# Reordered work on ScalarE and VectorE, moved modulation columns and output transposes, direct squares on TensorE, and four output transfers in a two-block transformer kernel

**Trace summary.** The page is one execution under the profiler, slowest core; times in us unless marked ns, Lnnn a source line. Parts: engine busy times, 40 slices in busy tenths (PEclk is TensorE's granted clock), DMA queues, the critical chain, the costliest instruction groups (busy, mean ns, idle before and its releaser), DMA issues.

```text
span 2383.7 us, 30540 instructions
## 1 busy us (share of the span) xinstructions
PE 2306.4 (97%) x11035; PEld 1833.9 (77%) x11035; DVE 1458.0 (61%) x2166; ACT 1183.4 (50%) x1621; POOL 552.8 (23%) x230
## 2 busy tenths in 40 slices
PE   7999999999999999999999999999979999999998
PEld 5766777788787667688888888888857788888786
DVE  5367674611162576678889888888887562244332
ACT  4244342222332344377787777777754742333333
POOL 4212323544422211210000000000022344423342
PEclk9999999999989999999999999999998999999999
DMA  8211238823333111379999999999961233322231
GB/s 228 54 45 45 73 105 246 274 80 95 108 113 90 51 46 44 136 301 356 375 389 389 373 369 386 387 384 362 376 242 58 80 99 97 88 71 71 63 97 62
DMA packets 321672, 435.51 MB, mean 183 GB/s; under 512 B 15088, under 2 KB 259232, under 8 KB 321568
## 3 DMA queue, kind: packets, MB, share of 16 engines
q1 hardware_dynamic: 301932, 402.58, 48.5%
q10 hardware_dynamic: 17332, 23.17, 3.1%
q0 software_dynamic: 2304, 8.39, 0.9%
HBM read 409.97 MB, written 22.02 MB: 181 GB/s over the span
## 4 chain that ended last, share of the span: by engine, by line
PE 86%; DVE 6%; DMA 4%; ACT 2%; issue 1%; SPq 0%; ACTq 0%; DVEq 0%
PE bank L838 20%; PE bank L1275 19%; PE bank L842 10%; PE bank L1286 9%; PE bank L1454 6%; PE bank L1151 5%; DMA mod_raw<-in_w_mod_dram 2%; PE bank L1126 2%; PE bank L1187 2%; PE bank L1168 2%; DVE mod_sum L2237 1%; PE bank L1294 1%; PE bank L1034 1%; PE bank L879 1%; PE bank L883 1%
## 5 line engine op out<-in xcount | busy, mean ns | idle before, releaser
L778 POOL TENSOR_TENSOR rest<-raw,head 128x1024 fp32r<-128x1024 f32 (+1 forms) x210 | 530.0, 2529 | 1055.3 <-ACT head L1581 1023.5
L2525 DVE TENSOR_TENSOR rest_m<-raw_m,head_m 128x1408 fp32r<-128x1408 f32 (+1 forms) x405 | 576.1, 1456 | 84.5 <-ACT head_m L1651 80.0
L1651 ACT ACTIVATE head_m<-raw_m 128x1408 fp32r<-128x1408 f32 (+1 forms) x405 | 495.1, 1251 | 106.4 <-DMA raw_m<-in_moe_wu_dram 37.4
L1581 ACT ACTIVATE head<-raw 128x1024 fp32r<-128x1024 f32 (+1 forms) x210 | 226.0, 1077 | 259.6 <-PE bank L842 181.7
L838 PE MATMUL bank<-HH,head 128*128 128x512 f32 x760 | 308.4, 406 | 10.6 <-DVE Q L2301 5.6
L838 PE MATMUL bank<-HL,head 128*128 128x512 f32 x760 | 301.9, 397 | 0.0
L1275 PE MATMUL bank<-head_m,XH 128*128 128x512 f32 x720 | 277.1, 385 | 2.3 <-DVE rest_m L2525 1.6
L1275 PE MATMUL bank<-head_m,XL 128*128 128x512 f32 x720 | 270.4, 375 | 0.0
L1275 PE MATMUL bank<-rest_m,XH 128*128 128x512 f32 x720 | 270.3, 375 | 0.0
L842 PE MATMUL bank<-HH,rest 128*128 128x512 f32 x760 | 192.7, 395 | 0.0
L838 PEld LDWEIGHTS bank<-HH,head 128*128 128x128 f32 x760 | 143.8, 189 | 51.9 <-issue 13.6
(11 more groups left out here) (457 smaller groups left out, 3860.7 us busy)
## 6 DMA issues: line engine op xcount, KB each, us to landing
raw_m<-in_moe_wg_dram SPq DMA_DIRECT2D x120, 704.0 KB, 8.1
raw_m<-in_moe_wu_dram SPq DMA_DIRECT2D x120, 704.0 KB, 7.1
raw_m<-in_moe_wd_dram SPq DMA_DIRECT2D x165, 512.0 KB, 5.0
raw<-in_w_in_dram SPq DMA_DIRECT2D x110, 512.0 KB, 4.0
raw<-in_w_o_dram SPq DMA_DIRECT2D x24, 512.0 KB, 4.0
mod_raw<-in_w_mod_dram ACTq DMA_DIRECT2D x12, 1024.0 KB, 6.5
raw<-in_ffn_wg_dram SPq DMA_DIRECT2D x22, 512.0 KB, 3.8
raw<-in_ffn_wu_dram SPq DMA_DIRECT2D x22, 512.0 KB, 3.9
```

The source lines that it names most:

```text
L778: pool.tensor_tensor(rest[slot][:, 0:kt, :], raw[slot][:, 0:kt, :], head[slot][:, 0:kt, :], ALU.subtract).then_inc(weights_split, 1)
L1581: act.activation(head[slot][:, 0:kt, :], raw[slot][:, 0:kt, :], ACT.Copy).then_inc(head_done, 1)
L1651: act.activation(head_m[at_ % HEADS_M][:, 0:w], raw_m[at_ % RAWS][:, 0:w], ACT.Copy) \
L2525: dve.tensor_tensor(rest_m[at_ % RAWS][:, 0:w], raw_m[at_ % RAWS][:, 0:w], head_m[at_ % HEADS_M][:, 0:w], ALU.subtract).then_inc(gran_spli ...
```

**Old kernel.**

- time, median of 3 runs: 2378.3 us (2377.86 to 2378.34)
- the profiled execution: its own time, its span: 2385.51 us, 2383.7 us
- TensorE busy, matmuls: 2306.4 us (97%), 11035
- VectorE, ScalarE, GpSimd busy: 61%, 50%, 23%
- mean granted TensorE clock: 0.981
- chain that ended last: TensorE 86%, VectorE 6%, DMA 4%, ScalarE 2%, issue 1%

**Computes.**

```python
def first_block(x, ...):                      # 2 layers
    h = layer_norm(x, ln_in_g, ln_in_b)
    for l in range(2):
        m = hybrid_mixer(h, ...)              # compressed, selected and windowed attention, short convolution
        h = layer_norm(ALPHA * h + m, ln1_g[l], ln1_b[l])
        f = swiglu(h, ...) if l == 0 else moe_swiglu(h, ...)      # top 2 of 8 experts
        h = layer_norm(ALPHA * h + f, ln2_g[l], ln2_b[l])
    return h

def second_block(x, c, ...):
    shift, scale, gate = jnp.split(silu(c) @ w_mod + b_mod, 3, axis=-1)      # the modulation
    h = rms_norm(x, g_norm) * (1.0 + scale) + shift
    x_rnn, z_rnn, q, k, v, z_attn, g_r, g_a = jnp.split(h @ w_in, IN_SPLITS, axis=-1)
    ...                                                     # gated recurrence, dilated attention
    merged = jax.nn.sigmoid(g_r + bg_r) * y_rnn + jax.nn.sigmoid(g_a + bg_a) * y_attn
    x = x + gate * (merged @ w_o)
    return rms_norm(x, g_final)
```

**Patch.** On ScalarE, the last expert slot's rows are copied out ahead of three weight heads; ScalarE and no longer VectorE copies the transposed values V, and TensorE waits for them only after its first scores; the sigmoids of the first two gates stand ahead of the copy of the last-but-one attention step, and one weight head behind the loop. On VectorE, the first query tile of layer 1 is taken ahead of the copies that wait for transferred keys; three small fills stand elsewhere; in the last stage each sum of squares stands ahead of the next tile's residual. TensorE does 12 of the 24 modulation columns between the down tiles of the dense part, and 12 instead of 24 in the norm behind it. The first four squares of the second block's row norm go to TensorE one by one, only the last four as two sums of pairs, and the third weight rest of that stage waits on GpSimd for both sums. The transposes of the output begin one tile later, the eighth square of the final norm goes to TensorE directly, and the output leaves in four transfers of whole rows instead of eight of half rows.

```diff
             for t in range(ST):
-                for b, ready in enumerate((y_left, y_right)):
-                    sp.wait_ge(ready, t + 1)
-                    sp.dma_start(out[0, t * P:(t + 1) * P, b * S:(b + 1) * S], y_tok[:, t, b * S:(b + 1) * S]) \
-                      .then_inc(y_out, 16)
+                sp.wait_ge(y_left, t + 1)
+                sp.wait_ge(y_right, t + 1)
+                sp.dma_start(out[0, t * P:(t + 1) * P, :], y_tok[:, t, :]).then_inc(y_out, 16)
...
@@ gpsimd
             pool.wait_ge(norm_T, KT)
-            run(BASE_2, N_ALL - BASE_2)
+            split(BASE_2, BASE_2 % RING, KT)
+            split(BASE_2 + 1, (BASE_2 + 1) % RING, KT)
+            pool.wait_ge(lsq_added, 3 * (KT - 1) + KT // 4)
+            run(BASE_2 + 2, N_ALL - BASE_2 - 2)
...
@@ tensor, row_statistics                     (N_SUMS = KT // 2 + KT // 4)
-                for j in range(KT // 2):
-                    pe.wait_ge(lsq_added, 3 * (KT - 1) + j + 1)
+                for j in range(N_SUMS):
+                    if j < KT // 2:
+                        pe.wait_ge(lsq_ready, 3 * KT + j + 1)
+                        place = j
+                    else:
+                        pe.wait_ge(lsq_added, 3 * (KT - 1) + j - KT // 2 + 1)
+                        place = 2 * (j - KT // 2)
...
@@ tensor, attention
-                pe.wait_ge(vg_ready, 3 * (l + 1))
...
                 scores(0)
+                pe.wait_ge(vg_ready, 3 * (l + 1))
                 compressed_turn(0)
...
@@ tensor, ffn
                         if last and j == 2:
                             norm_shift(2, BASE_MIX[1] - KT)
+                        if last and 3 <= j < 6:
+                            mod_columns(4 * (j - 3), 4 * (j - 2))
...
-                norm_statistics(2, (lambda: mod_columns(0, 7), lambda: mod_columns(7, 11),
-                                    lambda: mod_columns(11, N_MOD)))
+                norm_statistics(2, (lambda: mod_columns(12, 19), None, lambda: mod_columns(19, N_MOD)))
...
@@ tensor, the last stage
-                if k >= 1:
-                    pe.wait_ge(hg_ready, k)
+                for j in (0, 1) if k == 2 else (k - 1,) if k >= 3 else ():
+                    pe.wait_ge(hg_ready, j + 1)
                     for t in range(2):
-                        final_turn(t, k - 1, 3 + 2 * t + (k - 1) // 4)
+                        final_turn(t, j, 3 + 2 * t + j // 4)
...
+            taken(pe, B2_O + KT - 1)
+            pe.wait_ge(fsq_used, KT - 2)
+            for t in range(ST):
+                pe.matmul(bank[late[2]][:, t:t + 1], rstd[:, t * P:(t + 1) * P], mean_w[:, 0:1], start=(t == 0), stop=False)
+            pe.wait_ge(lsq_ready, 5 * KT)
+            for t in range(ST):
+                last = pe.matmul(bank[late[2]][:, t:t + 1], sq[:, (KT - 1) % 2, t * P:(t + 1) * P], mean_w[:, 0:1],
+                                 start=False, stop=(t == ST - 1))
+            last.then_inc(fsum_done, 1)
             pe.wait_ge(hg_ready, KT)
...
@@ scalar, squares
                     if i >= 4:
-                        act.wait_ge(sq_used, (i - 2) // 2)
+                        act.wait_ge(sq_used, i - 3)
...
@@ scalar, last_iteration of the experts
                     act.wait_ge(mix_ready, 2)
+                    slot_rows(s, s % 2, g0 + last - 1)
                     for k in range(3):
                         make_head(B2_X + k)
-                    slot_rows(s, s % 2, g0 + last - 1)
...
@@ scalar, mixer
                 values(1)
+                for b in range(2):
+                    act.wait_ge(vg_T, 3 * l + b + 2)
+                    act.activation(V[:, b, :, :], bank[5 + b][:, :].rearrange("p (t n) -> p t n", n=P), ACT.Copy) \
+                       .then_inc(vg_ready, 1)
...
@@ scalar, attention2
-                    turned(s)
-                    if i == 0 and h >= 1:
-                        head_out(h - 1)
-                    if last and i < 3:
-                        make_head(B2_GATE[i] + 3)
                     if last and i == 2:
                         act.wait_ge(tile_done, B2_GATE[1] + 1)
                         gate_in(0)
                         gate_in(1)
+                    turned(s)
+                    if i == 0 and h >= 1:
+                        head_out(h - 1)
+                    if last and i < 2:
+                        make_head(B2_GATE[i] + 3)
+                make_head(B2_GATE[2] + 3)
                 gate_in(2)
...
@@ vector, mixer
+                if l == 1:
+                    query_taken(0)
                 dve.wait_ge(dup_c, 64 * (l + 1))
...
-                for t in range(4):
-                    n = n0 + M_Q + t
-                    dve.wait_ge(tile_done, n + 1)
-                    take(dve.tensor_scalar(Q[:, t, :], bank[n % RING][:, :], SCALE1, None, ALU.mult), n)
+                for t in range(l, 4):
+                    query_taken(t)
...
@@ vector, attention
-                for b in range(2):
-                    dve.wait_ge(vg_T, 3 * l + b + 2)
-                    dve.tensor_copy(V[:, b, :, :], bank[5 + b][:, :].rearrange("p (t n) -> p t n", n=P)) \
-                       .then_inc(vg_ready, 1)
...
@@ vector, row norm of the second block
-                    if i in (3, 5):
-                        pair_added((i - 3) // 2)
-                pair_added(2)
-                pair_added(3)
+                pair_added(0)
+                pair_added(1)
...
@@ vector, the last stage
             for k in range(KT):
                 n = B2_O + k
+                if k >= 2:
+                    squared(k - 1)
                 dve.wait_ge(tile_done, n + 1)
                 take(dve.scalar_tensor_tensor(out=H[:, k, :], in0=bank[n % RING][:, :],
...
-                if k >= 2:
-                    squared(k - 1)
-            squared(KT - 1)
```

More of the change, by code:

```diff
@@ L195 @@
 FILL = 6
+N_SUMS = KT // 2 + KT // 4
 HALF_TURN = [(i + ROT // 2) % ROT for i in range(ROT)]
@@ L764, in _ @@
             for t in range(ST):
-                for b, ready in enumerate((y_left, y_right)):
-                    sp.wait_ge(ready, t + 1)
-                    sp.dma_start(out[0, t * P:(t + 1) * P, b * S:(b + 1) * S], y_tok[:, t, b * S:(b + 1) * S]) \
-                      .then_inc(y_out, 16)
-            sp.wait_ge(y_out, 16 * 2 * ST)
+                sp.wait_ge(y_left, t + 1)
+                sp.wait_ge(y_right, t + 1)
+                sp.dma_start(out[0, t * P:(t + 1) * P, :], y_tok[:, t, :]).then_inc(y_out, 16)
+            sp.wait_ge(y_out, 16 * ST)
         @block.gpsimd
@@ L943, in row_statistics @@
                 pe.wait_ge(h_taken, 1)
-                for j in range(KT // 2):
-                    pe.wait_ge(lsq_added, 3 * (KT - 1) + j + 1)
+                for j in range(N_SUMS):
[5 more added lines that the diff above has]
+                        place = 2 * (j - KT // 2)
                     for t in range(ST):
-                        last = pe.matmul(bank[4][:, t:t + 1], sq_ring[2 * j % 4][:, t * P:(t + 1) * P], mean_w[:, 0:1],
-                                         start=(j == 0 and t == 0), stop=(j == KT // 2 - 1 and t == ST - 1))
+                        last = pe.matmul(bank[4][:, t:t + 1], sq_ring[place][:, t * P:(t + 1) * P], mean_w[:, 0:1],
+                                         start=(j == 0 and t == 0), stop=(j == N_SUMS - 1 and t == ST - 1))
                     last.then_inc(sq_used, 1)
@@ L1544, in _ @@
                 final_turn(t, KT - 1, 4 + 2 * t)
[L1545 to L1551, removed]
+            final_turn(2, KT - 1, late[1]).then_inc(fsum_done, 1)
             pe.wait_ge(lstd_ready, 5)
@@ L1597, in squares @@
                     if i >= 4:
-                        act.wait_ge(sq_used, (i - 2) // 2)
+                        act.wait_ge(sq_used, i - 3)
                     act.activation(sq_ring[i % 4], H[:, k, :], ACT.Square).then_inc(lsq_ready, 1)
             def root():
-                act.wait_ge(sq_used, KT // 2)
+                act.wait_ge(sq_used, N_SUMS)
                 act.activation(nst[:, 1, :], bank[4][:, 0:ST], ACT.Sqrt, bias=eps[:, 1:2]).then_inc(lstd_ready, 1)
@@ L2116, in _ @@
             act.wait_ge(frs_ready, 1)
+            act.wait_ge(fsum_done, 2)
             late = [(B2_O + j) % RING for j in (5, 6, 7)]
@@ L2287, in mixer, with query_taken @@
                     step(dve.tensor_copy(A2[:, kv, 2, 0:CMP_PAIRS], par[:, c:c + CMP_PAIRS]))
+                def query_taken(t):
+                    n = n0 + M_Q + t
+                    dve.wait_ge(tile_done, n + 1)
+                    take(dve.tensor_scalar(Q[:, t, :], bank[n % RING][:, :], SCALE1, None, ALU.mult), n)
+                if l == 1:
+                    query_taken(0)
                 dve.wait_ge(dup_c, 64 * (l + 1))
@@ L2326, in attention @@
                 n0 = BASE_MIX[l] + 11
+                step(dve.memset(shade[:, 0:S - P], 0.0))
+                step(dve.tensor_copy(shade[:, S - P:S], causal))
                 dve.wait_ge(cs_done, l + 1)
@@ L2348, in attention @@
```

(15 more changed lines are left out.)

**Outcome.** New time over old: 0.9891, so faster.

| | before | after |
|---|---|---|
| time, median of 4 runs each | 2378.32 us (2377.86 to 2379.84) | 2353.71 us (2353.26 to 2356.5) |
| ratio, 95% interval | | 0.9891 (0.9878 to 0.9904): 25.9 us, 22.8 to 29.0 |
| span of the profiled execution | 2383.7 us | 2352.1 us |
| TensorE busy | 2306.4 us | 2294.8 us |
| mean granted TensorE clock, profiled execution | 0.981 | 0.988 |

The kernel is 24.6 us faster by the medians, against 19.8 us forecast. 2353.71 us lies at the very lower end of the range of 2353.5 to 2365.0 us, and the ratio, taken from the 2378.3 us of before, gives 2352.4 us, just outside it. The profiled execution of the kernel before was 7 us above its own median, so the two spans differ by 31.6 us, which is more than the change is worth.

The account below looks back on a forecast made before the run. TensorE, busy for 97% of the span, was taken as the bound, so only its waits and ill-timed work could be won. Eight terms summed to 19.2 us; with 0.6 us more, the forecast was 2358.5 us, between 2353.5 and 2365.0.

Parts of the forecast that it names:

- TensorE's waits bound these stages, and the edits take them away: Waits for expert rows, layer 1's Q, V, PT and H: removing them wins 4.1, 2.4, 3.2, 2.6 and 2.1 us.
- I take 0.6 us of it: Behind removed waits of 2 us or more, slow matmul starts may go too; 0.6 us counted, as new short waits may come.
- The prediction's price: After waits of 2 us or more, some eight matmuls start 0.43 us apart instead of 0.23: 1.5 us at a time.
- The expert rows alone: Expert rows copied ahead of three heads on ScalarE: TensorE's wait of 5.7 us loses about 4.1 us.
- Modulation columns: Twelve columns moved between down tiles cost 2.8 us there and clear 5.1 us from the norm; 2.7 us won after pacing.
- Direct squares: Second block's row norm: only 0.5 us won, since TensorE makes six sums of 1.8 us where it made four.
- The end: Final norm and output: an add of 0.61 us, and scaling plus three transposes, about 1.0 us, leave the path; 1.6 us.
- Four transfers: Output: four transfers move the same bytes as before, so they were given no gain.
- The strongest way to the other side: Relieved stages wait for something else, inserted columns cost 2.8 to 5.1 us, transfers start late: 2384 us; slower given 0.02.

**Why the prediction was right in direction and too small.**

The main cause of the measured gain of 24.6 us (ratio 0.9891, 0.9878 to 0.9904): short operations on ScalarE and VectorE no longer stand ahead of what TensorE waits for. The order edits alone, without the modulation columns, the direct squares and the last stage's sums and transfers, made the kernel 20.2 us faster (ratio 0.9915, 0.9900 to 0.9931; 18.6 us by the medians), where the waits that they take away add up to 15.0 us at most by its trace. The rest is put down to the clock: TensorE, idle for a shorter time, runs more of the matmuls behind at its full clock. Its share is the less certain one.

- **TensorE's waits bound these stages, and the edits take them away** (forecast: 4.1, 2.4, 3.2, 2.6 and 2.1 us for the expert rows, layer 1's query Q, the values V of both layers, the transposed attention weights PT and the third output tile, which waits for H). Right. TensorE's wait for the rows fell from 5.7 to 1.2 us, for V from 3.6 to 0.5, for PT from 2.6 to 0.7, for Q by 2.4, and the wait of 2.1 us for H went. With these edits alone the matmuls behind began 4.2 (rows), 2.6 (Q), 1.9 twice (V, two layers), 1.9 (PT) and 2.5 us (third output tile) sooner, 15.0 us in all, of which about 1 us comes back right behind. PT was taken too large by 0.7 us: ScalarE's copy now waits for TensorE's transposes, and TensorE 0.7 us for the copy.
- **"I take 0.6 us of it"**, of the clock that comes back where a wait goes. This is the step that failed, by its size: the order edits gave 20.2 us for 15.0 us of waits, so that 5.2 us are left (1.4 to 8.8 by the interval), where 0.6 us was counted. That it is the clock rests on the mean granted clock, which rose from 0.9821 (52 runs of the kernel before) to 0.9853 with the order edits (6 runs) and 0.988 in the kernel after; at the 1.6 us per 0.001 that the runs of the kernel before show, the first step is worth 5.1 us, an estimate. The prediction's price, 1.5 us for each time that eight matmuls start 0.43 us apart, was right for the third output tile and too small for the expert rows, where seven passes at 0.85 us instead of 0.43 cost 2.7 us. It then supposed that new short waits would bring most of it back. They did so only in part: with 20 matmuls that nobody reads put into the wait for the rows, and no wait removed, the stage was 3.2 us shorter, 1.5 us were given back in the next 20 us, and the kernel took 2.9 us less (0 to 5.5).
- **The expert rows alone** were worth 6.4 us (3.8 to 8.8) against 4.1 forecast.
- **Modulation columns: 2.8 us in, 5.1 us out, 2.7 us in all.** As forecast, as far as the runs can tell: alone they gave 2.9 us (ratio 0.9988, 0.9976 to 1.0000), an interval that begins at 0; the down tiles ended 2.6 us later. In the traces the stage gained more, 3.3 us in the kernel after, as the stretch at the half clock was shorter too; but in a kernel with the squares' edit alone the same stage was 1.6 us shorter with nothing edited in it.
- **Direct squares: 0.5 us, "since TensorE now makes six sums of 1.8 us"**. The second term that was too small. Alone, with GpSimd's third weight rest held back until both pair sums, they gave 3.6 us (1.0 to 6.2), and by the traces 2.3 us in their own stage. TensorE's wait ahead of them fell from 3.3 to 1.0 us, as it now ends at the first square and no longer at the first pair; and the first squares follow the dense transposes, when the clock is still full, so that their passes take 0.11 us, and only the later ones 0.21 us. Without that hold it was 1.9 us (4.3 faster to 0.7 slower), and the stage 2.1 us shorter: the hold is worth 0.2 us by the traces, and the runs don't show it.
- **The end: 1.6 us.** Nearly: 1.15 us. The add, the scaling and three transposes left the path, but the eight passes of the six summed squares (0.79 us) run behind 13 transposes, and the direct eighth square, ready at 2342.2 us, waits for them until 2342.8.
- **Four transfers: nothing.** Right: 7.8 us from first output to end, against 8.0.
- **The strongest way to the other side** was that the relieved stages would wait for something else. No trace shows it: the waits left where an edit took one away are 1.2 us and less.

The Trainium skill, TensorE: Matmul & The Clock Gate, section What's actually happening, says that the array's clock is halved by default and that activity releases it, with two levels only, 1.2 and 2.4 GHz. The traces agree: cut into single microseconds, the kernel before was granted 1.00 or 0.50 from 1758 to 1794 us, but for the three in which the clock changed (0.67, 0.92 and 0.91), and the idle 5.7 us were followed by passes at 0.85 us instead of 0.43. The same section puts the ramp penalty at under 1% of a typical kernel span. Here the mean granted clock was 0.982 before and 0.988 after. At full price that would be 1.8% and 1.2% of the span; at the 1.6 us per 0.001 that the runs of the kernel before show it is 1.2% and 0.8%, all four being estimates. So the kernel before lies above that figure, and whether the kernel after does depends on the price.

What stays open: how the gain of each single wait divides into wait and clock. In single traces the slow passes were also missing where nothing was edited: in the last attention steps of the kernel with the expert rows' edit alone, and in the third output tile of the one with the 20 added matmuls. So that they are missing in the kernel after is not in every place the work of the edit there. The three parts measured alone, 20.2, 2.9 and 3.6 us, with 1.3 us for the end by the trace, add up to 28.0 us, against 25.9 (22.8 to 29.0) for the whole; the difference lies within the intervals.

**What to carry to other kernels.**

Where a dense TensorE stage is broken by a wait of some microseconds, look first at what stands in program order ahead of the awaited operation on the slower engine; moving three weight copies or two sigmoids behind it cost nothing here that the runs show, as their own users come later. Count such a wait with what it does to the matmuls behind it: here a third again of its length on average (5.2 us on 15.0; the interval allows a tenth to six tenths). Single passes of small reductions were cheapest here right behind dense work, where they ran at 0.11 us, and dearest late in a thin stretch, at 0.21 us.

**What the runs showed of the hardware.**

The kernel before, unchanged, took from 2375.2 to 2388.0 us in 35 runs on one chip, and its mean granted clock ran from 0.980 to 0.986: over 52 runs on the two chips used the two have a correlation of -0.73, and 0.001 of mean clock goes with 1.6 us. Full price would be 2.4 us (0.001 of 2382 us). A part of the time at the half clock falls into waits, such as the 1.2 us ahead of the rows in the kernel with their edit alone; that this is the whole difference is not shown. So one trace shows a stage with or without the slow passes by chance: the last attention steps took up to 2.6 us less in the five kernels that leave them as they were than in the first trace, and the third output tile up to 1.5 us less. The clock isn't the only source of the spread: layer 0's wait for Q, which no edit touches, was 0.6 to 5.4 us in the eight traces. TensorE needn't be idle for the clock to fall: in the kernel after it worked through 48 passes of 128x1 from 1765.5 to 1773.5 us almost without a gap, and they went from 0.11 to 0.21 us each as the granted clock fell to half at 1768.4 us.
